# Modulation vectors of a two-block transformer: two partition groups, each with half the outputs

**Profile.** One profiled execution on the slowest core, in us unless ns is written; L12 is line 12 of the kernel. 1 busy time (PEld: TensorE's weight loads), 2 busy tenths in 40 slices (PEclk: granted clock), 3 DMA queues, 4 the chain that ended last, 5 costly groups with the idle time before them and its releaser, 6 DMA issues. The chain is left out here.

```text
span 1806.0 us, 35803 instructions
## 1 busy us (share of the span) xinstructions
PE 1747.5 (97%) x14215; PEld 1709.8 (95%) x14215; DVE 1382.4 (77%) x1621; ACT 912.2 (51%) x1267; POOL 261.5 (14%) x423
## 2 busy tenths in 40 slices
PE   6999999999999999999999999899999998899999
PEld 5999999999999999989999998899999997699999
DVE  6767798687668877767967789769888898778555
ACT  3433377763335433456533366566444556655443
POOL 1411110011002011010110134411110121200000
PEclk9999999999999999999999999999999998999999
DMA  9988857459876888746697847335889492137450
GB/s 347 372 305 277 298 171 256 152 176 327 298 270 233 281 286 289 261 176 221 239 320 258 298 160 252 106 121 198 298 301 286 136 242 98 48 129 256 166 184 24
DMA packets 256071, 411.42 MB, mean 228 GB/s; under 512 B 17975, under 2 KB 200801, under 8 KB 255841
## 3 DMA queue, kind: packets, MB, share of 16 engines
q1 hardware_dynamic: 223032, 290.79, 49.2%
q0 software_dynamic: 32432, 119.04, 17.7%
q10 hardware_dynamic: 504, 0.18, 0.0%
HBM read 408.90 MB, written 2.63 MB: 228 GB/s over the span
## 5 line engine op out<-in xcount | busy, mean ns | idle before, releaser
L2678 DVE TENSOR_TENSOR lo<-raw,hi 128x2048 fp32r<-128x2048 f32 (+1 forms) x257 | 582.0, 2267 | 234.5 <-ACT hi L2512 234.0
L2512 ACT CAST hi<-raw 128x2048 fp32r<-128x2048 f32 (+1 forms) x266 | 498.4, 1876 | 387.2 <-PE dacc L2244 186.1
L2242 PE MATMUL up<-operand_hi,hi 128*128 128x256 f32 x1952 | 554.4, 284 | 3.6 <-DVE lo L2678 3.6
L2243 PE MATMUL up<-operand_lo,hi 128*128 128x256 f32 x1952 | 553.8, 284 | 0.0
L2244 PE MATMUL up<-operand_hi,lo 128*128 128x256 f32 x1952 | 553.6, 284 | 0.0
L2242 PEld LDWEIGHTS up<-operand_hi,hi 128*128 128x128 f32 x1952 | 375.9, 193 | 4.5 <-DVE lo L2678 4.4
L2243 PEld LDWEIGHTS up<-operand_lo,hi 128*128 128x128 f32 x1952 | 376.0, 193 | 0.0
L2244 PEld LDWEIGHTS up<-operand_hi,lo 128*128 128x128 f32 x1952 | 375.9, 193 | 0.0
L2242 PE MATMUL dacc<-act_hi,hi 128*128 128x256 f32 x1056 | 300.6, 285 | 3.4 <-DVE act_lo L2891 3.4
L2244 PE MATMUL dacc<-act_hi,lo 128*128 128x256 f32 x1056 | 299.8, 284 | 0.0
L2243 PE MATMUL dacc<-act_lo,hi 128*128 128x256 f32 x1056 | 299.2, 283 | 0.0
(11 more groups left out here) (432 smaller groups left out, 2784.4 us busy)
## 6 DMA issues: line engine op xcount, KB each, us to landing
ada<-in_ada_w_dram POOLq DMA_DIRECT2D x224, 512.0 KB, 6.0
raw<-in_ffn_wg_dram SPq DMA_DIRECT2D x88, 512.0 KB, 4.9
raw<-in_ffn_wu_dram SPq DMA_DIRECT2D x88, 512.0 KB, 5.3
raw<-in_ffn_wd_dram SPq DMA_DIRECT2D x88, 512.0 KB, 5.1
raw<-in_ffn_w_up_dram SPq DMA_DIRECT2D x88, 512.0 KB, 4.5
raw<-in_ffn_w_down_dram SPq DMA_DIRECT2D x46, 512.0 KB, 4.4
raw<-in_hg_w_in_dram SPq DMA_DIRECT2D x32, 512.0 KB, 6.0
raw<-in_attn_w_qkv_dram SPq DMA_DIRECT2D x24, 512.0 KB, 7.0
```

Source lines behind the costliest of these rows:

```text
L2242: pe.matmul(o, stat[0], mov[0], start=start, stop=False, skip_group_check=True)
L2243: pe.matmul(o, stat[0], mov[1], start=False, stop=False, skip_group_check=True)
L2512: last = act.copy(put(slab(hi, s, SPL)), take(slab(raw, s, RAW)))
L2678: last = dve.tensor_tensor(put(slab(lo, s, SPL)), take(slab(raw, s, RAW)), put(slab(hi, s, SPL)).bitcast(F32), ALU.subtract)
```

**Timings so far.**

- median of three runs: 1809.39 us (1809.24 to 1810.08)
- span of the profiled execution: 1806.0 us
- TensorE busy, matmuls: 1747.5 us, 97%
- VectorE busy: 1382.4 us, 77%
- ScalarE busy: 912.2 us, 51%
- GpSimd busy: 261.5 us, 14%
- accumulations of ada tiles (L2716, buffer `ada` into `ada_acc`): x199, 257.3 us
- issues of ada tiles by GpSimd: x224, 119.0 us
- DMA, mean over the span: 228 GB/s

**Task.**

```python
c_act = jax.nn.silu(c)                       # 1 x 1024
for i in range(DEPTH):
    mod = c_act @ ada_w[i] + ada_b[i]        # 1024 x 9*1024 (second block: 6*1024)
    sh1, sc1, g1, sh2, sc2, g2, sh3, sc3, g3 = jnp.split(mod, N_MOD, axis=-1)
    h = modulate(rms_norm(x, ln_ffn1[i]), sh1, sc1)
    x = x + 0.5 * g1[:, None, :] * swiglu(h, ffn1_wg[i], ffn1_wu[i], ffn1_wd[i])
    ...
```

**Modification.** The partitions are taken as 64 pairs. A tile of 128 rows is worked in two steps j = 0, 1 of 64 rows: partition 2q holds the first 512 outputs of row 128k + 64j + q, and partition 2q+1 the last 512 of the same row. The accumulator is 128 x 512. `c` has to stand twice, once for each partition of a pair, and in 16 columns for each block, so VectorE spreads it before the transpose (`c_wide`). The sum over partitions now keeps even and odd ones apart: the moving operand is `group_ones` of two columns (ones on even, ones on odd partitions), and 4 matmuls give all 8 columns. Each tile is fetched by two transfers of 256 KB instead of one of 512 KB, with runs of 2048 bytes instead of 4096; `ada_step` counts steps, two to a tile. `weight_ready`, on which nobody waits, gives its semaphore to `c_spread`.

```diff
+AG = 2
+AW = D // AG
+AQ = P // AG
+ASTEPS = KB * AG
...
         def ada_load(eng, v, k, it=0, source=None):
...
+            for j in range(AG):
+                eng.dma_start(ada_place(m)[:, j * AW:(j + 1) * AW],
+                              source[j * AQ:(j + 1) * AQ, :].rearrange("q (g n) -> q g n", g=AG)).then_inc(full, 16)
...
             def ada_sum(v, it=0, o=bank(misc, 1)):
-                pe.wait_ge(S["ada_step"], KB * (v + 1) + KB * it)
+                pe.wait_ge(S["ada_step"], ASTEPS * (v + 1) + ASTEPS * it)
                 if v >= 1:
                     pe.wait_ge(S["mod_done"], v + it)
-                for k in range(KB):
-                    last = pe.matmul(o[:, k:k + 1], acc_of(v)[:, k * P:(k + 1) * P], ones[:, 0:1],
+                by_group = o[:, 0:KB].rearrange("p (g h) -> p g h", g=AG)
+                for h in range(KB // AG):
+                    last = pe.matmul(by_group[:, :, h], acc_of(v)[:, h * P:(h + 1) * P], group_ones[:, :],
                                      start=True, stop=True, skip_group_check=True)
...
+                for j in range(AG):
+                    t = ada_place(m)[:, j * AW:(j + 1) * AW]
+                    i = (ASTEPS if v >= V2 else 0) + k * AG + j
+                    c = c_col[:, i:i + 1]
+                    if k == 0 and j == 0:
+                        dve.tensor_scalar(acc, t, c, None, ALU.mult).then_inc(S["ada_step"], 1)
+                    else:
+                        dve.wait_ge(S["ada_step"], AG * m + j + ASTEPS * it)
+                        dve.scalar_tensor_tensor(acc, t, c, acc, ALU.mult, ALU.add).then_inc(S["ada_step"], 1)
...
+            dve.wait_ge(S["const_done"], 1)
+            dve.wait_ge(S["c_in"], 32)
+            dve.tensor_copy(c_wide[0:2 * ASTEPS, :].rearrange("i (q g) -> i q g", g=AG),
+                            c_rows[0:2 * ASTEPS, :].unsqueeze(2).to_broadcast([2 * ASTEPS, AQ, AG])).then_inc(S["c_spread"], 1)
+            dve.tensor_reduce(group_ones[:, :], ident.rearrange("p (q g) -> p g q", g=AG), AX, ALU.add)
```

More of the change, by code:

```diff
@@ L137, in build @@
         small = sb("small", 160)
+        c_col = sb("c_col", 2 * ASTEPS)
+        group_ones = sb("group_ones", AG)
         work = sb("work", 12500)
@@ L163, in build @@
         a_col = small[:, 8:16]
-        c_col = small[:, 16:32]
         neg_lam = small[:, 32:33]
@@ L340, in build @@
         lam_in = view(11264, 11520)
-        c_rows = view(7712, 7840)
+        c_rows, c_wide = view(7712, 7776), view(7840, 7968)
         vg_sb = view(2048, 4096)
@@ L1995, in acc_of @@
         def acc_of(v):
-            return view(8192, 9216) if v == 1 else ada_acc
+            return view(8192, 8192 + AW) if v == 1 else ada_acc[:, 0:AW]
         def ada_place(m):
@@ L2014, in ada_load @@
             if ATILES <= m < ATILES + 8:
[L2015 to L2022, removed]
+                full = ada_early[m - ATILES]
+            else:
+                full = (ada_first if v < 2 else ada_full)[m % ATILES]
+                if v >= 2:
+                    eng.wait_ge(S["ada_step"], AG * (m - ATILES + 1) + ASTEPS * it)
+                elif m >= ATILES:
+                    eng.wait_ge(S["ada_step"], AG * (m % ATILES + 1))
+            source = ada_source(v, k) if source is None else source
+            for j in range(AG):
+                eng.dma_start(ada_place(m)[:, j * AW:(j + 1) * AW],
+                              source[j * AQ:(j + 1) * AQ, :].rearrange("q (g n) -> q g n", g=AG)).then_inc(full, 16)
         @block.sync
@@ L2031, in load @@
                 elif s >= 2:
-                    sp.wait_ge(S["ada_step"], 2 * s + 2)
+                    sp.wait_ge(S["ada_step"], AG * (2 * s + 2))
                 for place, src in sources:
@@ L2066, in ffn @@
                 load(b + FFN_SLABS - 1, 0, down_src(p, FI - 1))
-            for r0, name in ((0, "c"), (KB, "c_2")):
-                sp.dma_start(c_rows[r0:r0 + KB, :], T[name].rearrange("b (k p) -> (b k) p", p=P)).then_inc(S["c_in"], 16)
+            for r0, name in ((0, "c"), (ASTEPS, "c_2")):
+                sp.dma_start(c_rows[r0:r0 + ASTEPS, 0:AQ],
+                             T[name].rearrange("b (i q) -> (b i) q", q=AQ)).then_inc(S["c_in"], 16)
             for k in range(ATILES):
@@ L2457, in ffn @@
                 down(FI - 1, stop=True)
-            pe.wait_ge(S["c_in"], 32)
+            pe.wait_ge(S["c_spread"], 1)
             pe.wait_ge(S["const_done"], 1)
-            pe.transpose(bank(misc, 0)[:, 0:2 * KB], c_rows[0:2 * KB, :], ident[0:2 * KB, 0:2 * KB]).then_inc(S["cols_psum"], 1)
+            pe.transpose(bank(misc, 0)[:, 0:2 * ASTEPS], c_wide[0:2 * ASTEPS, :],
+                         ident[0:2 * ASTEPS, 0:2 * ASTEPS]).then_inc(S["cols_psum"], 1)
             pe.wait_ge(S["x_loaded"], 16)
@@ L2550, in norm @@
                     act.wait_ge(S["gain_ready"], 2)
-                    act.activation(gain_weight[:, :], gain_sq[:, :], ACT.Identity, bias=eps_col).then_inc(S["weight_ready"], 1)
+                    act.activation(gain_weight[:, :], gain_sq[:, :], ACT.Identity, bias=eps_col)
                     split_hi(0)
@@ L2649, in _ @@
             act.wait_ge(S["cols_psum"], 1)
-            act.activation(c_col, bank(misc, 0)[:, 0:2 * KB], ACT.Silu).then_inc(S["c_ready"], 1)
+            act.activation(c_col[:, :], bank(misc, 0)[:, 0:2 * ASTEPS], ACT.Silu).then_inc(S["c_ready"], 1)
             for tile, r0, src, o in rows_plan[1::2]:
@@ L2700, in ada_tile @@
                 m = v * KB + k
-                t = ada_place(m)
-                c = c_col[:, (8 if v >= V2 else 0) + k:(8 if v >= V2 else 0) + k + 1]
                 if ATILES <= m < ATILES + 8:
-                    dve.wait_ge(ada_early[m - ATILES], 16)
+                    dve.wait_ge(ada_early[m - ATILES], 16 * AG)
                 elif v < 2:
-                    dve.wait_ge(ada_first[m % ATILES], 16 if m < ATILES else 32)
+                    dve.wait_ge(ada_first[m % ATILES], 16 * AG * (1 if m < ATILES else 2))
                 else:
[L2708 to L2717, removed]
+                    dve.wait_ge(ada_full[m % ATILES], 16 * AG * (m // ATILES + 1 - FIRST_ROUNDS) + 32 * AG * it)
+                if k == 0 and v > 1:
+                    dve.wait_ge(S["ada_summed"], v + it)
+                acc = acc_of(v)
+                for j in range(AG):
[4 more added lines that the diff above has]
+                        dve.tensor_scalar(acc, t, c, None, ALU.mult).then_inc(S["ada_step"], 1)
+                    else:
+                        dve.wait_ge(S["ada_step"], AG * m + j + ASTEPS * it)
+                        dve.scalar_tensor_tensor(acc, t, c, acc, ALU.mult, ALU.add).then_inc(S["ada_step"], 1)
             def mod_vector(v, it=0, psum=bank(misc, 1)):
```

2 lines of the change are left out of this document (1 added, 1 removed).

**Estimate beforehand.** TensorE's instruction stream was taken to bound the five loops with modulation vectors. Terms -17.0 - 1.7 - 0.7 + 1.25 + 0.4 + 1.2 - 0.4 + 1.5 = -15.45 took 1809.4 to 1794.0 us; range 1789.5 to 1801.

**After the run.** Run time went down by 0.51%.

The changed kernel takes 1800.49 us (1795.61 to 1802.17), the kernel before 1809.32 (1806.76 to 1810.08): 8.8 us less, a ratio of 0.9949, 95% interval 0.9938 to 0.9961. The forecast was 1794.0, 15.4 less. So the direction and the range (1789.5 to 1801) held, and some six microseconds of the expected gain are missing. The profiled execution has a span of 1800.4 us and a time of 1802.17, the highest of the changed kernel's four.

A forecast was written before the change was run, and what follows sets the result against it.

The forecast's parts named there:

- The sums: In the loops, 20 modulation-vector sums each save 0.85 us on TensorE, -17.0; the attention's and C1's, -1.7 more.
- VectorE's tile: Wherever a tile is worked: two dependent 512-wide instructions cost +0.25 us a tile in the loops, +0.31 outside, mostly covered.
- C0's end: VectorE is already last at the end of C0; five tiles dearer by 0.25, +1.25, no gain from the sum.
- The ends of F0 to F3: After the last three tiles VectorE becomes last; only 0.17 of 0.85 is gained, four times, -0.7.
- the word "even": GpSimd's issues behind tile 3: second half goes out 0.5 us later, tile 7 is wanted 0.5 later, no cost.
- The start: Up to the first product: tiles +2.75, halved sum -1.7, SP's added transfers 0 to 3.4, taken as 0.5; together +1.5.
- H: Gated linear recurrence: three dearer VectorE tiles ahead of the first level, which GpSimd and TensorE await, +1.2; wait 2.9.
- H's sum: Sum in the gated linear recurrence, before a product needing VectorE's low halves: 0 to -0.85, taken as -0.4.
- Second iterations of C0 and C1: Six dearer tiles, 2.15 us, against slack of 1.93 before a split; a stall of 0.2 in each, +0.4.
- The clock: Rival: a longer idle in H or at C0's end adds a half-clock stretch, half of 7 us: 1797.5; chance 0.06.
- signs of being wrong: In the profile: passes over 35.6 us with waits on `lo`, records above 0.12 us, or new stretches at half clock.
- VectorE becomes the bound at more places: Rival: a tile +0.5 instead of +0.25, costing C0's loops, F ends, C0's end, H, start about +7: 1801; chance 0.17.

The follow-up runs named there:

- The doubled sums: Changed kernel with each of a sum's four matmuls issued twice, so 16 records again: 1816.87 us, 16.4 over the changed kernel.
- The tile's earlier place: Changed kernel with tile 3 of the vector under way taken into the first FFN iteration of a pass: 1791.82 us, ratio to before 0.9898.
- ScalarE's issues: Changed kernel with 12 second halves of the first two vectors' tiles issued in the start by ScalarE's queue instead of SP's: 1798.30 us.
- the kernel with the column halves: Kernel before with each tile fetched as two 256 KB transfers of 512 columns, VectorE's instructions and the sum unchanged: 1811.94 us, ratio 1.0021.

**Why the prediction was right, and where it was off.**

- **The sums: right, a little small.** I took 0.85; the sum gains 0.89. Over 20 passes 17.9 instead of 17.0, and 1.8 instead of 1.7 for the attention's and C1's. The doubled sums give 0.112 us a record, which is the 0.113 that I had worked out from L479. The 0.107 that I preferred is 1.70/16, the whole distance over the number of records, and a mean over a sum isn't what one record more or less costs. The prediction sets 107 ns for a weight load beside it and calls that agreement; the measured 0.112 decides.
- **VectorE's tile: right.** 0.75 to 0.76 us an instruction and 0.03 between dependent ones in the loops, so a tile is 1.57 instead of 1.32; C0's end lost 1.28 us against 1.25 in the sum (TensorE's stream, after minus before, goes from 7.83 us ahead to 6.55). An instruction's part, 2 x 0.759 - 1.293 = 0.23, is nearer to my 0.21 than to the 158 ns that the prediction sets beside it. Outside the loops eight take 6.46, 1.63 a tile against 1.39: +0.25 and not +0.31.
- **The ends of F0 to F3: the step that failed.** The sum had -0.7 there. The two profiles of the changed kernel have 8.8 and 7.8 us from sum to product in the four, against 6.8 before: +1.9 and +1.0. VectorE's part was right: where tile 7 doesn't wait, the distance is 1.54 to 1.59, as forecast (1.70 - 0.17). What failed is the word "even" for the transfers. Count at the end of F0 from the start of tile 3, whose use frees the buffer of tile 7. The second half is issued after 2.76 us, where the whole tile was after 1.93: tile 3 takes longer, and the first half's issue lies between. And VectorE wants tile 7 after 8.78 us instead of 8.84, not 0.5 later, since in the shorter pass it waits 0.36 us for ScalarE's `hi` on the way and not 1.43. The whole tile landed 0.6 us before it was wanted; a second half lands 5.1 to 6.9 us after its issue, and is late at six of the eight ends. The tile's earlier place took the wait away, so the moment of the issue is what matters; that run alone would not prove it, since it also has a tile less in the last stretch, but the distances of 1.5 plus the wait do.
- **The start: the other step that failed,** +1.5 in the sum and 5.8 and 5.0 in the two profiles. Three terms. VectorE's +2.75 was 2.3. The transfers were bounded by 0 and 3.4 and taken at 0.5, and the first tile behind the first four was there 2.3 later: I leaned on a full queue behind the issues; the DMA share of the first 22 us falls from 0.91 to 0.84, so it is less full than before, but with ScalarE's issues it is 0.90 and the tile comes no earlier. Why it lands late stays open. And ScalarE was not looked at, which cost 1.8 to 2.8: rows 7 name it as the releaser, its queue holds the slab's cast, and the cast of the kernel before ended 2.1 us ahead of `operand_hi`, while SP issues 16 more transfers ahead of that slab. I did not follow SP's queue behind the added issues to the engine that waits for its data.
- **H: too dear.** +1.2 in the sum. The first level waits 2.03 us, not 2.9; the stream loses 0.4 in one profile and 0.2 in the other. The group of two splits and the tiles ahead have more room than I read. H's sum, taken at -0.4 as the middle of 0 and -0.85, gained 0.3 in the first profile and lost 0.4 in the second: there the product behind it waits 1.1 us for VectorE's `operand_lo`.
- **Second iterations of C0 and C1:** +0.4 in the sum, nothing to be seen in C0, where the stream gains the whole 0.89. At +0.25 a tile the six before the split come to 1.85, under the slack of 1.93.
- **The clock: a rival that came true in part.** I gave a new stretch 0.06 and looked for it in H or at C0's end. New stretches at half clock were also one of my signs of being wrong. They stand behind the ends of F0 to F3, one in the first profile and two in the second, 1.5 us each, right behind the stall that I didn't foresee.

By these terms, without the clock: -17.9 - 1.8 + 1.0 + 1.3 + 0 + 0.2 + 0.4 + 5.0 = -11.8 for the second profile, whose span is 11.5 below that of the earlier trace rows; the first has +1.9, +5.8, +0.4 for H and -0.3 for H's sum: -10.6, and its span is 5.6 below. With the stretches behind the ends of F0 to F3 (+1.5 and +3.0) and the clock's rise in the start (+0.7 and -0.6, product against product) it is -8.4 and -9.4. What is left, +2.8 and -2.1, lies in H, N and the rest, where the half clock differs between executions; it was not tested. The account closes to three us and no better, which is also how far executions of one kernel differ: 2.2 us between the two spans before, 5.9 between the two changed.

That the range held owes something to luck. The result is 0.5 us inside its upper end, two of the changed kernel's eight executions lie over it, and that end came from the rival "VectorE becomes the bound at more places", 1801. It named the right places, the F ends and the start. But what moved the time there was the late second half, the order of the queues and the half clock, not the gaps on VectorE.

**What to carry to other kernels.**

Where a transfer or an instruction is cut in two, follow every later instruction of the issuing queue to the engine that waits for its data, and read that engine's own fixed order: the cost came from a slab behind the tiles and from a cast ahead of the operand. A gain on the bounding engine shortens the time that everything else has to arrive, so slack must be taken from the new, shorter pass. Where two costs are each hidden alone, try them together, and when a stall is found, look whether a unit of work can go one slot earlier: that was worth nearly as much as the change. Read the granted clock right behind each new stall of TensorE: here such a stall of about one us cost another 1.5 in seven cases of 16.

**What the runs showed of the hardware.**

In these runs an issue's cost follows the pattern, not the bytes. A whole tile, 128 rows of 4 KB, took 0.43 us of SP and 0.53 of GpSimd; its column half, 128 rows of 2 KB, took 0.43 and 0.54; the change's half, 64 rows each cut in two for two partitions, takes 0.61 on both:

```profile
L2026 POOL DMA_DIRECT2D ada<-in_ada_w_dram x448: 538/538/691, 31.1 to 1647.7; - x150
L2026 SPq DMA_DIRECT2D ada<-in_ada_w_dram x16: 364/432/2408, 1.7 to 25.5; - x16
```

These are the rows of the kernel with the column halves (ns min/median/max), to be read beside the changed kernel's above. I had priced the new issues from the earlier trace rows and from SP's 0.43. And half the bytes are far from half the time: a half lands 4.8 us after GpSimd's issue in the median, a whole tile 6.0. Executions of one kernel differ in their stretches at half clock (31.3 and 36.7 us, 42.2 and 36.6), most of all in H and N, while the waits that follow from the queues come back at their places, with sizes that vary by up to 1 us. Behind the ends of F0 to F3 a stretch at half clock stands only in kernels in which TensorE stalls there.
